# A hybrid attention/S5/MoE decoder step: adaLN rows, stores, the decode bias and the GLU moved to other places in the program

## The diff under test

- GpSimd makes adaLN rows 5 and 6 ahead of the recurrence matrices (chat), rows 7 and 8 behind them; the initial state h0 is loaded later.
- The one-hot rows come into the ring ahead of u's weights, and TensorE computes the decode bias between k and u.
- The stores of v and k are issued at three places among the projections instead of all behind them.
- The GLU tables lie in another place and are loaded from inside the recurrence loop; the GLU starts right behind the last attention step, with the last recurrence steps, the transposes of the attention rows and the second decode group's softmax woven into it.
- The sample rows come last in the output projection.

```diff
-ORDER3 = (0, 1, 2, QT, 3)
+ORDER3 = (0, 1, 2, 3, QT)
...
-              + [("ada", 7), ("ada", 8), ("win", U_)] + [("ada", c) for c in range(9, N_ADA)])
+              + [("ada", 7), ("ada", 8), ("oh", 0), ("win", U_)] + [("ada", c) for c in range(9, N_ADA)])
...
-    glu = at("glu", [P, 2, 4, P], W + 2048)
+    glu = at("glu", [P, 2, 4, P], QK)
...
     (GpSimd)
+        for c in (5, 6):
+            mod_chunk(c)
         pool.wait_ge(s("h0"), 32)
         for m in range(TDEC):
...
-        for c in range(N_EARLY + 1, N_ADA - 3):
+        for c in (7, 8):
             mod_chunk(c)
         pool.wait_ge(s("z"), 24)
-        for b, n in enumerate(("h0_re", "h0_im")):
-            pool.dma_start(h0[:, b, :, :], I[n]).then_inc(s("h0"), 16)
         o(pool.memset(tmat[:, :, :], 0.0))
...
         for c in range(N_ADA - 3, N_ADA):
             mod_chunk(c)
+        pool.wait_ge(s("ada"), N_ADA)
+        for b, n in enumerate(("h0_re", "h0_im")):
+            pool.dma_start(h0[:, b, :, :], I[n]).then_inc(s("h0"), 16)
...
+            if t == STT // 2 + 2:
+                pool.wait_ge(s("S"), HEADS * QT // 2)
+                pool.wait_ge(s("qbd"), 1)
+                pool.dma_start(glu[:, 0, :, :], I["glu_a"]).then_inc(s("glul"), 16)
+                pool.dma_start(glu[:, 1, :, :], I["glu_b"]).then_inc(s("glul"), 16)
...
-        pool.wait_ge(s("attT"), QT)
-        pool.dma_start(glu[:, 0, :, :], I["glu_a"]).then_inc(s("glul"), 16)
-        pool.dma_start(glu[:, 1, :, :], I["glu_b"]).then_inc(s("glul"), 16)
...
         pool.wait_ge(s("buread"), STT)
+        pool.wait_ge(s("att"), HEADS * QT)
+        pool.wait_ge(s("kvst"), 48)
...
     (ScalarE)
-        act.wait_ge(s("za"), 12)
-        act.wait_ge(s("zd"), 12)
-        act.wait_ge(s("ve"), NT)
-        act.dma_start(O["kT"]..., qkT[:, 4:8, :]).then_inc(s("kvst"), 16)
-        act.dma_start(O["v"][0:SEQ, :]..., vrow[:, 0:QT, :]).then_inc(s("kvst"), 16)
-        act.dma_start(O["v"][SEQ:NTOK, :], vrow[0:NS, QT, :]).then_inc(s("kvst"), 16)
+            if z == 1:
+                act.wait_ge(s("ve"), NT)
+                act.dma_start(O["v"][0:SEQ, :]..., vrow[:, 0:QT, :]).then_inc(s("kvst"), 16)
+            if z == 5:
+                act.dma_start(O["v"][SEQ:NTOK, :], vrow[0:NS, QT, :]).then_inc(s("kvst"), 16)
+            if z == 8:
+                act.wait_ge(s("za"), 8)
+                act.wait_ge(s("zd"), 8)
+                act.dma_start(O["kT"]..., qkT[:, 4:8, :]).then_inc(s("kvst"), 16)
...
-        dec_exp(1)
+        gelu_step(NST)
+        gelu_step(NST + 1)
+        act.wait_ge(s("kvst"), 48)
         tokens(0)
+        square_rows()
         gate_tanh(0, 0)
+        gelu_step(NST + 2)
         tokens(1)
         gate_tanh(0, 1)
-        dec_probs(1)
+        gelu_step(NST + 3)
+        dec_exp(1)
         ssm_out(0)
         gate_tanh(1, 0)
         tokens(2)
+        gelu_step(NST + 4)
         gate_tanh(1, 1)
         ssm_out(1)
+        dec_probs(1)
...
         gate_tanh(3, 0)
+        act.wait_ge(s("dPtd"), 2)
+        wo_a(0)
         gate_tanh(3, 1)
         ssm_out(3)
-        act.wait_ge(s("dPtd"), 2)
-        wo_a(0)
         wo_a(1)
...
     (TensorE; VectorE's order follows it)
+            if kind == K_:
+                decode_bias()
...
-        pe.wait_ge(s("dbias"), 1)
...
+            else:
+                pe.wait_ge(s("dbias"), 1)       (first turn of the probabilities)
...
-        for st in range(NST + 2, LAST_STEP):
-            s5_step(st)
-        for j in range(QT):
-            att_t(j)
+        pe.wait_ge(s("P"), NST)
         s5_tokens(0)
-        dec_probs_t(1)
+        pe.wait_ge(s("ptr"), NST)
+        pe.wait_ge(s("att"), NST)
         s5_glu(0, 0)
+        s5_step(NST + 2)
         s5_tokens(1)
         s5_glu(0, 1)
-        s5_sum(0)
+        att_t(0)
         s5_glu(1, 0)
         s5_tokens(2)
         s5_glu(1, 1)
-        s5_sum(1)
+        att_t(1)
+        s5_sum(0)
+        dec_probs_t(1)
         s5_glu(2, 0)
         s5_tokens(3)
         s5_glu(2, 1)
-        s5_sum(2)
+        att_t(2)
+        s5_sum(1)
         s5_glu(3, 0)
+        att_t(3)
         wo(0, 0)
         s5_glu(3, 1)
+        s5_sum(2)
         wo(1, 0)
         s5_sum(3)
```

More of the change, by code:

```diff
@@ L96 @@
               + [("win", V_), ("ada", 4), ("win", Q_), ("ada", 5), ("ada", 6), ("win", K_)]
-              + [("ada", 7), ("ada", 8), ("win", U_)] + [("ada", c) for c in range(9, N_ADA)])
+              + [("ada", 7), ("ada", 8), ("oh", 0), ("win", U_)] + [("ada", c) for c in range(9, N_ADA)])
 IT = {what: i for i, what in enumerate(RING_ORDER)}
-IT_OH = len(RING_ORDER)
-IT_KV = IT_OH + 1
+IT_OH = IT["oh", 0]
+IT_KV = len(RING_ORDER)
 IT_WO = IT_KV + 2 * NSEQ
@@ L447, in used @@
     def used(eng, i):
-        if i < IT_OH:
+        if i < IT_KV:
             kind, c = RING_ORDER[i]
-            if kind == "ada":
+            if kind == "oh":
+                eng.wait_ge(s("dbp"), 1)
+            elif kind == "ada":
                 eng.wait_ge(s("ada"), c + 1)
@@ L456, in used @@
                 eng.wait_ge(s("z"), 8 * ((Q_, K_, U_).index(c) + 1))
-        elif i == IT_OH:
-            eng.wait_ge(s("dbp"), 1)
         else:
@@ L495, in item @@
             r = ring[i % R1]
-            if i < IT_OH:
+            if i == IT_OH:
+                dst, src = r[0:BUCKETS + 1, 0:TDEC * DK], I["oh_decode"]
+            elif i < IT_KV:
                 kind, c = RING_ORDER[i]
@@ L499, in item @@
                 dst = r[:, :].rearrange("p (k n) -> p k n", k=KD)
-            elif i == IT_OH:
-                dst, src = r[0:BUCKETS + 1, 0:TDEC * DK], I["oh_decode"]
             else:
@@ L886, in _ @@
                 mod_store(m)
-        act.wait_ge(s("za"), 12)
-        act.wait_ge(s("zd"), 12)
-        act.wait_ge(s("ve"), NT)
-        act.dma_start(O["kT"].rearrange("(c p) t -> p c t", p=P), qkT[:, 4:8, :]).then_inc(s("kvst"), 16)
-        act.dma_start(O["v"][0:SEQ, :].rearrange("(j p) n -> p j n", p=P), vrow[:, 0:QT, :]).then_inc(s("kvst"), 16)
-        act.dma_start(O["v"][SEQ:NTOK, :], vrow[0:NS, QT, :]).then_inc(s("kvst"), 16)
+            if z == 1:
+                act.wait_ge(s("ve"), NT)
+                act.dma_start(O["v"][0:SEQ, :].rearrange("(j p) n -> p j n", p=P), vrow[:, 0:QT, :])\
+                    .then_inc(s("kvst"), 16)
+            if z == 5:
[3 more added lines that the diff above has]
+                act.wait_ge(s("zd"), 8)
+                act.dma_start(O["kT"].rearrange("(c p) t -> p c t", p=P), qkT[:, 4:8, :]).then_inc(s("kvst"), 16)
         def dec_exp(g):
@@ L946, in _, with square_rows @@
                 dec_probs(0)
-        gelu_step(HEADS * QT)
-        gelu_step(HEADS * QT + 1)
-        act.wait_ge(s("att"), HEADS * QT)
-        for j in range(QT):
[L952 to L957, removed]
+        def square_rows():
+            act.wait_ge(s("att"), HEADS * QT)
+            for j in range(QT):
+                ins = f((Sb, PTs)[j // 2][:, j % 2, :], att[:, j, :], ACT.Square, accum_out=stat[:, j:j + 1])
+            ins.then_inc(s("sq"), 1)
+            act.wait_ge(s("sq"), NT + 1)
+            root(0, QT, P, AW).then_inc(s("rt"), 1)
         def tokens(q):
@@ L990, in wo_a @@
             ins.then_inc(s("woa"), 1)
-        dec_exp(1)
+        NST = HEADS * QT
+        gelu_step(NST)
+        gelu_step(NST + 1)
+        act.wait_ge(s("kvst"), 48)
         tokens(0)
+        square_rows()
         gate_tanh(0, 0)
+        gelu_step(NST + 2)
         tokens(1)
         gate_tanh(0, 1)
-        dec_probs(1)
+        gelu_step(NST + 3)
+        dec_exp(1)
         ssm_out(0)
@@ L1479, in att_out @@
             w = TW[j]
-            bank = 2 + j % 2 if j < QT else 7
+            bank = 4 if j < QT else 7
             dve.wait_ge(s("attT"), j + 1)
@@ L1498, in ssum @@
             v.tensor_copy(dstat[:, 32 + NT * q:32 + NT * (q + 1)], ps[:, 5, 0:NT]).then_inc(s("gluo"), 1)
+        dec_softmax(1)
         dve.wait_ge(s("att"), NST)
@@ L1504, in _ @@
             ts_(att[:, j, :], att[:, j, :], stat[:, 56 + j:57 + j], None, ALU.mult).then_inc(s("attn"), 1)
-        for st in range(NST + 2, LAST_STEP + 1):
-            s5_step(st)
-        dec_softmax(1)
-        dve.wait_ge(s("gel"), STT)
[L1509 to L1514, removed]
+        gated(0, 0)
+        s5_step(NST + 2)
+        gated(0, 1)
+        s5_step(NST + 3)
+        s5_step(NST + 4)
+        dve.wait_ge(s("gel"), STT)
+        att_out(0)
         gated(1, 0)
         gated(1, 1)
-        ssum(1)
+        att_out(1)
+        ssum(0)
+        dec_probs(1)
         gated(2, 0)
         gated(2, 1)
+        att_out(2)
+        ssum(1)
         gated(3, 0)
+        att_out(3)
         gated(3, 1)
@@ L1909, in _, with decode_bias @@
                 h_t(j + 2)
+        def decode_bias():
+            wait_item(pe, IT_OH)
+            pe.wait_ge(s("padt"), 1)
+            rows = ring[IT_OH % R1]
+            for b, (c0, c1) in enumerate(((0, 512), (512, DK))):
```

(19 more changed lines are left out.)

## What the kernel has to compute

```python
mod = silu(c) @ ada_w + ada_b                # adaLN: 6 rows of 1024 per sequence
h = rmsnorm(x) * (1 + sc1) + sh1
z = h @ w_in                                 # [q | k | v | u], 512 columns each
att = dilated_attn_prompt(q, k, v, rel_bias) # 512 prompt tokens
    # 8 sequences x 4 sample tokens: dilated_attn_decode over a cache
y = s5(u)                                    # complex diagonal recurrence, GELU
y = (y @ glu_a) * sigmoid(y @ glu_b)         # GLU by groups of 16 channels
x = x + g1 * (concat(rmsnorm(att), rmsnorm(y)) @ w_out)
x = x + g2 * hier_moe(rmsnorm(x) * (1 + sc2) + sh2)
return rmsnorm(x), k, v, states
```

## Where the time went without the edit

| what | value |
|---|---|
| median of 3 runs | 920.05 us (911.97 to 4147.36) |
| the profiled execution's own time, and its span | 909.1 us, 907.3 us |
| TensorE busy | 736.3 us (81%) |
| granted TensorE clock, mean of the span | 0.89 |
| 141 to 171 us: TensorE, GpSimd busy of 30 us | 16.58, 26.75 |
| 376 to 400 us: TensorE busy of 24 us | 9.79 |
| 376 to 400 us: share of the DMA engines | 1.00 |
| 555 to 864 us (experts): TensorE busy of 309 us | 293.21 |
| w_in column block, from issue to landing, median | 23.4 us |
| GLU tables, from issue to landing | 8.1 and 10.5 us |
| output projection of the last token tile in the chain of waits | 16.25 us from 498.01 |

### Its profile

The page is one execution under the profiler, slowest core; times in us unless marked ns, Lnnn a source line. Parts: engine busy times, 40 slices in busy tenths (PEclk is TensorE's granted clock), DMA queues, the critical chain, the costliest instruction groups (busy, mean ns, idle before and its releaser), DMA issues.

```text
span 907.3 us, 10467 instructions
## 1 busy us (share of the span) xinstructions
PE 736.3 (81%) x3994; PEld 423.1 (47%) x3994; DVE 308.5 (34%) x815; ACT 169.9 (19%) x416; POOL 168.1 (19%) x274
## 2 busy tenths in 40 slices
PE   1399999499699999747899844999999999999800
PEld 1286587388365655435345443444433444444200
DVE  2733256435164645421056354111011111111038
ACT  1331000024132333422122110111011111111032
POOL 1225228402333233220000001000000000000063
PEclk9688999699589899869999855999999999999955
DMA  9960298062912626495095343684989999999452
GB/s 319 380 246 8 89 286 301 6 249 94 401 39 66 292 80 269 162 391 57 3 345 213 106 161 127 248 306 167 400 288 403 407 397 397 402 396 400 155 197 98
DMA packets 83129, 212.08 MB, mean 234 GB/s; under 512 B 3516, under 2 KB 9948, under 8 KB 80997
## 3 DMA queue, kind: packets, MB, share of 16 engines
q1 hardware_dynamic: 69254, 179.89, 54.3%
q0 software_dynamic: 5472, 19.16, 6.1%
q10 hardware_dynamic: 8352, 12.34, 3.9%
HBM read 197.18 MB, written 17.86 MB: 237 GB/s over the span
## 4 chain that ended last, share of the span: by engine, by line
PE 66%; DVE 10%; DMA 8%; POOL 7%; issue 4%; ACT 3%; ACTq 2%; SPq 1%; DVEq 0%; POOLq 0%
PE ps L2258 19%; PE ps L2261 12%; PE ps L2143 7%; PE ps L1925 5%; PE ps L1805 5%; PE ps L1894 3%; DMA ct_im<-in_ct_im 3%; DMA ring<-in_cache_k 2%; PE ps L1958 2%; PE ps L1956 2%; PE ps L1990 1%; PE ps L1976 1%; PE ps L2019 1%; DMA glu<-in_glu_b 1%; DMA modrow<-in_modrow 1%
## 5 line engine op out<-in xcount | busy, mean ns | idle before, releaser
L2258 PE MATMUL ps<-ering,xgT 128*128 128x512 f32 x256 | 114.9, 604 | 2.5 <-ACT xgT L801 1.7
L1925 PE MATMUL ps<-hT,ring 128*128 128x272 f32 x384 | 91.0, 399 | 13.6 <-ACT qkT L801 13.6
L1925 PEld LDWEIGHTS ps<-hT,ring 128*128 128x128 f32 x384 | 73.9, 193 | 30.0 <-ACT qkT L801 14.0
L2258 PEld LDWEIGHTS ps<-ering,xgT 128*128 128x128 f32 x256 | 48.5, 193 | 63.4 <-issue 60.1
L2261 PE MATMUL ps<-ering,xgT 128*64 128x512 f32 x320 | 70.7, 595 | 1.2 <-ACT xgT L801 1.2
L768 POOL DMA_INDIRECT xg<-h_d,gidx x13 | 12.4, 951 | 242.6 <-PE ps L1805 209.9
L2258 PE MATMUL ps<-ering,aT 128*128 128x512 f32 x128 | 56.2, 593 | 0.0
L1818 PE MATMUL ps<-ring,silu_c 128*32 128x128 f32 x768 | 27.3, 308 | 26.1 <-DMA ring<-in_ada_w 26.1
L2261 PEld LDWEIGHTS ps<-ering,xgT 128*64 128x64 f32 x320 | 22.6, 137 | 44.6 <-issue 43.3
L1718 DVE SCALAR_TENSOR_TENSOR a_t<-a_t,ps 128x512 f32<-128x512 f32 x13 | 8.9, 687 | 96.6 <-ACT a_t L801 96.6
L1818 PEld LDWEIGHTS ps<-ring,silu_c 128*32 128x32 f32 x768 | 24.7, 125 | 28.3 <-issue 18.5
(11 more groups left out here) (426 smaller groups left out, 1123.6 us busy)
## 6 DMA issues: line engine op xcount, KB each, us to landing
ering<-in_w_gate SPq DMA_DIRECT2D x16, 2048.0 KB, 18.1
ering<-in_w_up SPq DMA_DIRECT2D x16, 2048.0 KB, 17.2
ering<-in_w_down SPq DMA_DIRECT2D x16, 2048.0 KB, 19.9
ring<-in_ada_w SPq DMA_DIRECT2D x12, 2048.0 KB, 12.9
ring<-in_cache_k SPq DMA_DIRECT2D x8, 1792.0 KB, 10.8
ring<-in_cache_v SPq DMA_DIRECT2D x8, 1792.0 KB, 13.4
ring<-in_w_in SPq DMA_DIRECT2D x4, 2048.0 KB, 23.4
y_d<-ysb ACTq DMA_DIRECT2D x26, 256.0 KB, 6.1
```

What stands on the lines that cost most here:

```text
L1925: ins = mm(out, r[:, 512 * k + P * c:512 * k + P * (c + 1)], hT[:, k, cols], start=k == 0, stop=k == KD - 1)
L2258: return mm(out, lhsT=lhs, rhs=ering[slots[0]][:, cols], start=k == 0, stop=k == n - 1)
```

## Forecast, written ahead of the run

TensorE was taken to bound the touched stretches, only through its waits. 15 us in the first stretch, 16 in the second and 4 from the sample rows made about 35 us off 909 to 920: 880 us, range 864 to 897.

## Timing with the edit

New time over old: 0.9528, so faster.

| what | before | after |
|---|---|---|
| median of the timed runs | 920.35 us | 873.59 us (870.02 to 877.76) |
| ratio, with its 95% interval | | 0.9528 (0.9494 to 0.9562) |
| span of the profiled execution | 907.3 us | 876.0 us |
| TensorE busy | 736.3 us (81%) | 737.0 us (84%) |

By the ratio the kernel is 4.7% faster, 43.4 us of 920.35, with the same TensorE work; the medians differ by 46.8 us. The profiled execution of after is the slowest of its four, that of before, at 909.1 us, quicker than all its four timed runs, so the two spans differ by only 31.3 us.

The account below looks back on a forecast made before the run.

Parts of the forecast that it names:

- Sample rows last in the output projection: End of the output projection: sample rows last shorten it by 4 us, an estimate.
- The hole in the k projection: Middle of k: adaLN rows 5 and 6 made first remove TensorE's 13.59 us wait and about 2 us lower clock: about 15 us.
- The bias and the stores: Around u: the moved decode bias and the stores no longer holding ScalarE for 8.29 us nearly cancel.
- The first exponential: Behind u: with the stores no longer holding ScalarE, it comes about 16 us after u instead of 24.
- The decode bias: 9.62 us, perhaps 6.5 behind busy matmuls: only moves from behind u to ahead of it, covering the load of u's weights.
- The second stretch: GLU to first output tile: GLU chain starts near 383 rather than 400.77, woven work costs some, eviction wait goes: 16 us.
- GLU tables that land early: GLU start: tables land long before needed instead of at 400.8, 18 us, less 4 to 5 for woven transposes and recurrence steps.
- The term of 3.19 us: Output projection: ScalarE's earlier eviction of the first output tile takes out a 3.19 us wait.
- The rest was to move as a whole: Outside the stretches given gains: the prediction says the expert stage moves as a whole, and gives the attention loop no term.
- The other end that the forecast named: 908 us, if u's weights came 10 us after the bias and the woven GLU chain lost its lead to ScalarE and VectorE queues.

## Afterwards

### Why the time fell as forecast, and where the forecast's steps were off

The forecast was 880 us, with 864 to 897 as its range; the kernel took 873.59. The main cause has two halves of about equal size. GpSimd made two adaLN rows ahead of 24 recurrence operations instead of behind them, which closed a 13.59 us hole in TensorE's k projection: with that order alone undone the kernel took 890.76 us, 17.2 more. And the GLU, the recurrence rest and the attention transposes were woven together right behind the last attention step: with that order undone, and the GLU tables still loaded early, it took 893.73 us, 20.1 more. Sample rows last in the output projection add 8.8 (7.0 of them shown in the trace) and the spread stores 5.8 by the same kind of run, the move of the decode bias takes 8.7 away. These five add up to 43.2 us by medians, where the whole is 46.8, and to 49.2 by ratios, where the whole is 43.4. One more piece was not tried alone: the load of the initial state took 1.1 us of GpSimd's time ahead of the last adaLN rows, and now comes behind them.

- **The hole in the k projection, forecast at 15 us, right.** ScalarE's eviction of k waited in program order behind a store of an adaLN row which GpSimd had not yet made. With the rows made late again TensorE idles 14.80 us at the same place, and its first transpose of attention probabilities comes 17.6 us later.
- **The bias and the stores were to cancel nearly; nearly right as a sum, wrong in one part.** The last of the three stores of k and v held ScalarE for 8.29 us; with them put back behind u the kernel took 5.8 us more. The first exponential was to come 16 us behind u instead of 24; it came 15.9 us behind u, where the kernel before had 25.2. The decode bias, moved from behind the u projection to ahead of it, was said to move only, and to be useful where it went because it covers the load of u's weights. That step failed: with the bias behind u again, where the scores wait for the last adaLN row in any case, the kernel took 864.88 us, 8.7 less. The forecast itself had noted that wait, and did not draw from it that the bias used to have a free place there. And the load had to be covered only because the change put the bias's one-hot rows ahead of it in the ring: with them behind it, u's weights were asked for 30 us sooner and u started without a listed wait. The net is -2.9 us instead of 0.
- **The second stretch, forecast at 16 us, right in direction, wrong in its reason and too small.** It was put down to GLU tables that land early, 18 us, less 4 to 5 for the work woven into the GLU. That step failed. With early tables in the old order the second output tile came 57.9 us behind the last value product, which ends the attention, against 58.5 with late ones: 0.6 us. The GLU did start 7 us sooner, but ran at a lower granted clock (0.72 against 0.92), and 5.9 of the 7 us went there. The term of 3.19 us for ScalarE's earlier eviction of the first output tile held: that wait is gone, and is back in the old order. What pays is the order, 37.4 to 40.2 us in the six kernels that have it. From the old order with early tables to the changed kernel TensorE's idle time in that stretch fell from 18.0 to 7.2 us, and its busy time for the same matmuls from 39.9 to 30.3, at a granted clock of 0.91 instead of 0.73: about half of the gain is waits, half is the clock. Why the clock stayed low in one and not in the other was not tested. The Trainium skill, "TensorE: Matmul & The Clock Gate", section "What's actually happening", has two levels, 1.2 and 2.4 GHz, and says that activity releases the lower one; the traces agree on the two levels, as the same four matmuls take 2.18 or 1.18 us. Waits of 2.3 us stood ahead of GLU pieces that ran at 1.18 us (before) and at 2.18 us (old order, early tables), so these waits alone do not tell which level came.
- **Sample rows last in the output projection, an estimate of 4 us, too small.** The stretch from the third tile's projection to the last logits fell by 7.0 us. About 2.4 us of that is the last prompt tile, whose first half took 9.54 us a little behind a wait for VectorE and now takes 7.11 without one.
- **The rest was to move as a whole; the attention loop did not.** Before, it took 129.4 us from that first transpose to the last value product in its one profile; all seven later executions took 132.9 to 141.7. The part that is longer in all seven begins at the second group's key products: from there to the last value product it took 22.3 us before, at a granted clock of 1.00, and 23.4 to 30.3 later (30.3 in the changed kernel, at 0.78). TensorE waits longer for the keys there, 1.32 us before and 2.13 to 3.68 later, and behind it six of the seven have a lower granted clock, 0.77 to 0.94. The GLU tables, now loaded beside the keys, delay them by a little over 1 us (the slowest key load landed 17.4 to 17.7 us after its issue with them, 16.1 and 16.3 without). But with the tables loaded two recurrence steps sooner the kernel took 872.93 us, no measurable gain, so the tables are not shown to cost time, and why the loop is longer stays open beyond that.

By the medians the forecast's sum of 35 us is short by some 8 to 12: 4 at the woven order, 5 at the sample rows, 2 at the hole, less 3 at the bias and the stores. That the time fell inside the range owes something to luck: the costly move of the bias and the longer attention loop were set off by an order and sample rows that gained more than their terms. The other end that the forecast named, 908 us with u's weights 10 us late, did not happen: TensorE's weight load waited 0.9 us for them.

### What to carry to other kernels

Where an engine stands idle, look for the in-order program in between: here ScalarE had a store in front of an eviction, and that store waited for a third engine that was busy with work nobody needed yet. Work that is moved out of a stretch gains only if nothing else holds that stretch; the decode bias had been hidden behind a wait, and became visible where it went. The chain of short dependent steps of the GLU over three engines became shorter when TensorE had other work between them; removing one wait alone, 7 us, came back as 5.9 us of lower clock.

### What was not expected of the hardware

- The issue of a 64 KB store took 8.29 us (7.64 in the run with the stores put back) right behind two stores of about 1 MB on the same engine's queue. With the three spread out the same issue took 0.35 us.
- Two loads of 256 KB landed in 3.0 and 3.1 us alone, and in 8.5 and 11.7 us beside 7.3 MB of key cache issued 4 us earlier by another engine. The Trainium skill, "DMA: Bandwidth & Descriptors", section "Queues, rings and completion order", says that each DMA engine takes turns between the queues it has work for, packet by packet; the trace agrees in that the later, smaller loads had landed by 339.7 us while TensorE waited for the last keys until 347.09, and the slowest key load took 17.4 to 17.7 us with them and 16.1 to 16.3 without.
